# Loading x in five pieces, moving the constants behind it, and starting on one K tile at a time

## The chip, the cores and the metric

The kernel runs on one core of one Trainium2 chip. It is one program for five engines: TensorE (PE) multiplies, VectorE (DVE) and ScalarE (ACT) work on tiles, SyncE (SP) issues nearly all transfers, GpSimd (POOL) a few small ones. The metric is the device time of one execution in microseconds, the median of several; lower is better.

## The reference

A transformer of three blocks over 256 positions of width 2048, in float32. What matters here is its beginning: the first thing computed is the normed x times a wide matrix.

```python
def mixer_a(h, w_in, w_out):
    b, s, _ = h.shape
    q, k, v, g = jnp.split(h @ w_in, 4, axis=-1)          # w_in 2048 x 8192
    heads = lambda t: t.reshape(b, s, SB_HEADS, SB_HEAD_DIM)
    o = stick_breaking_attention(heads(q), heads(k), heads(v)).reshape(b, s, SB_WIDTH)
    return (o * jax.nn.silu(g)) @ w_out

def first_block(x, p, norm_pre, norm_post, w_in_a, w_out_a, ...):
    for i in range(N_A):
        out = mixer_a(rms_norm(x, norm_pre[i]), w_in_a[i], w_out_a[i])
        x = residual_update(x, out, norm_post[i], p[i], w_ple_proj[i], w_ple_gate[i])
    kv = shared_kv(x, kv_norm, w_dkv, kv_latent_norm, w_uk, w_uv, cos, sin)
    ...                                                    # a second mixer, then a third block with a wide feed-forward part
```

## The kernel before

**Products.** Every matrix product is computed with weights and activations split in two parts each, high and low, and three of the four partial products. A weight chunk of 128 x 1024 floats (two K tiles of 128 rows by 512 columns) is loaded into one of three buffers RAW (`NRAW`). ACT rounds it to WH (`split_hi`), DVE computes the rest, WL = RAW - WH (`split_lo`), into one of four buffers each (`NSPL`). The activations H hold the high part in 256 columns and the low part in the next 256. TensorE then makes for each tile of the chunk one product of 512 columns with WH and one of 256 columns with WL; this pair is the unit of the work, eight pairs to a chunk. The first group of products, `q0`, has 16 K tiles, so eight chunks, and each group is followed by its eviction from PSUM.

**The order.** A `Plan` writes one list of steps. `feed` adds a chunk: first the splits up to three chunks ahead (`self.splits(i + AHEAD - 1)`), then the first half of the chunk's products, one unit of the background queue, the second half, one unit of the foreground queue and one more of the background queue. The foreground queue begins with units that fetch x, the background queue holds the row sums of the norm and small set-up work. Every engine walks the one list and does its part of each step in order, so a step on which an engine waits holds back all that stands behind it on that engine.

**The beginning.** x lies in memory with positions as rows; XN holds it so in SBUF. `xfetch(c)` turns the feature tiles c and c+1: four transposes on TensorE into PSUM bank 4 or 5, then a copy on DVE to xT. `xgain(c)` makes H from xT: two ACTIVATEs on ACT for the high part, two SCALAR_TENSOR_TENSORs on DVE for the low part. `gain0` turns the gains of the norms, which both need. The list opens with `gain0`, `xfetch(0)`, `xfetch(2)`, `xgain(0)`, `xfetch(4)`, `xgain(2)`; the first chunk's products and splits come behind these.

**Transfers.** SP's queue has the identity (64 KB), then x in four parts of 512 KB with the first three weight chunks (512 KB each) between them, then one chunk at each `split_lo`, when the DVE has freed its RAW buffer. ACT's queue has the gains of the first norms (64 KB), the constants CS (640 KB) and NG (128 KB), all issued at the start. POOL's queue has p (256 KB) and small inputs, issued at the start as well. CS is first read by the row sum of the norm (`ones`), a background step.

Of the kernel before, what the change touches and what calls it, by code (L numbers as in the profile page):

```python
# [14 lines left out]
ACT = mybir.ActivationFunctionType  # L15
AX = mybir.AxisListType

P = 128
# [8 lines left out]
NRAW = 3  # L27
# [7 lines left out]
RESB = ((0, 1), (1, 1)) + tuple((c, 2) for c in range(2, KD, 2))  # L35
YPARTS = ((0, 0, 1024), (0, 1024, 2048), (1, 0, 1024), (1, 1024, 1536), (1, 1536, 2048))
APART = (("mixpost", 7),)
QBLOCKS = ((0, P), (P, 384))


class Signals:
# [8 lines left out]
    def ev(self, sem, *names, by=1):  # L50
        n = self.count.get(sem, 0) + by
        self.count[sem] = n
        for name in names:
            self.when[name] = (sem, n)
        return sem, by
# [4 lines left out]
    def at(self, *name):  # L60
        return self.when[name] if self.final else None
# [26 lines left out]
class Group:  # L88
# [18 lines left out]
    one: bool = False  # L107
    slow: bool = False
    late: bool = False
    k0: int = 0  # L110
    war: tuple = ()
    banks: list = field(default_factory=list)
    bank_war: dict = field(default_factory=dict)
    chunks: list = field(default_factory=list)
# [9 lines left out]
class Plan:  # L124
# [61 lines left out]

    def feed(self, g):

        ci = len(g.chunks) * g.per
        ks = g.kts[ci:ci + g.per]  # L190
        w = g.nt * P
        if g.view:
            parts = [p for j, k in enumerate(ks) for p in g.view(j, k)]
        else:
            parts = [(0, len(ks) * w, g.src[ks[0] * P:(ks[-1] + 1) * P, g.c0:g.c0 + w]
                      .rearrange("(c p) n -> p c n", p=P))]
        i = len(self.chunks)
        self.chunks.append((parts, len(ks) * w))
        g.chunks.append(i)
        self.splits(i + AHEAD - 1)  # L200
        for k in ks:
            self.need((*g.x, k))
        self.put("chunk", i, g.name, ci, ks, 0)
        self.turn(self.bg)
        self.put("chunk", i, g.name, ci, ks, 1)
        self.turn(self.fg)
        self.turn(self.bg)

    def rest(self, g):
        while len(g.chunks) * g.per < len(g.kts):  # L210
            self.feed(g)

    def dense(self, g, banks=None):
# [13 lines left out]
def build(nc, a, cst, onehot, gains, lams, out):  # L227
    ctx = ExitStack()
    with ctx:
# [79 lines left out]
        def sem(name):  # L309
# [9 lines left out]
                                                                            "dve_att", "small"))  # L319

        raw_in = [sem(f"raw_in{i}") for i in range(NRAW)]
        in_names = ["ident", "x0", "x1", "x2", "x3", "gain0", "cst", "neg", "p0", "gain1", "oh", "mr", "rb", "lm",
                    "bv", "p1", "rt", "grow"]
        landed = {n: sem(f"in_{n}") for n in in_names}
        out_done = sem("out_done")
# [15 lines left out]
        def ordered(total):  # L341
# [21 lines left out]
            def xfetch(c):  # L363
                return do("xfetch", c, makes=[("xcopy", c)], bank=[4 + c // 2 % 2],
                          frees=[(4 + c // 2 % 2, ("xcopy", c))])

            def xgain(c):
                return do("xgain", c, makes=[("h0", c), ("h0", c + 1)])
# [17 lines left out]
            xfetch(0)()  # L386
            xfetch(2)()
            xgain(0)()
            xfetch(4)()
            xgain(2)()  # L390
            units = [both(xfetch(c + 2), xgain(c)) if c + 2 < KD else xgain(c) for c in range(4, KD, 2)]
            units += [square("pre0", 0)]
            units += [both(square("pre0", i), addsq("pre0", i)) for i in range(1, 7)]
# [23 lines left out]
            def head(name, c0, dst, war, **kw):  # L417
                g = Group(name, w, c0, 4, K16, H, h, dst=dst, war=war, **kw)
                pl.dense(g)
                pl.evict(g)  # L420

            for j in range(4):
                s = j % 2
                if j >= 2:
                    pl.need(("o0", 4 * (j - 2) + 3))
                war = (("pv", "A", 2 * j - 3),) if j >= 2 else ()
                if j == 1:
                    pl.need(("p", 0))
                    war = (("lam",), ("in", "bv"), ("gain1",), ("consts",))
                norm = "pre0" if j else ""  # L430
                head(f"q{j}", 512 * j, qT[s], war, scale=P ** -0.5, norm=norm, late=not j)
                head(f"k{j}", D + 512 * j, kT[s], war, norm=norm, late=not j)
                pl.need(("rc", "pre0"))
                head(f"v{j}", 2 * D + 512 * j, Vn[s], war, natural=True, norm="pre0")
                if j == 0:
                    pl.put("late_scale", "q0", "pre0", False)
                    pl.put("late_scale", "k0", "pre0", False)
                pl.bg.append(att_a(2 * j))
                pl.bg.append(att_a(2 * j + 1))
                head(f"g{j}", 3 * D + 512 * j, gT[s], war, norm="pre0", silu=True)  # L440
                pl.made.add(("g", "A", j))
# [342 lines left out]
        def tensor_engine(e):  # L784
# [71 lines left out]
            for kind, *args in steps:  # L856
# [5 lines left out]
                elif kind == "xfetch":  # L862
                    c, war = args
                    b = 4 + c // 2 % 2
                    pe.wait_ge(at("in", f"x{c // 4}"), at(*war) if war else None)
                    for j in range(2):
                        for t in range(2):
                            m = tr(ps[:, b, j * S + t * P:j * S + (t + 1) * P], XN[:, t, (c + j) * P:(c + j + 1) * P])
# [130 lines left out]
        def scalar_engine(e):  # L999
# [25 lines left out]
            for kind, *args in steps:  # L1025
# [23 lines left out]
                elif kind == "nat":  # L1049
# [7 lines left out]
                    else:  # L1057
                        m = act(g.dst[:, :, :], ps[:, b:b + 2, :], ACT.Copy)
                    m.then_inc(*ev(copied, ("free", g.name, 0), ("ready", g.name, 0)))
                elif kind == "xgain":  # L1060
                    c, = args
                    ac.wait_ge(at("xcopy", c), at("gain0",))
# [170 lines left out]

        def scalar_loads(e):
            e.dma_start(GN[:, 0, :], gains[0:P, :]).then_inc(*ev(landed["gain0"], ("in", "gain0"), by=16))
            e.dma_start(CS[:, P:NCST], cst[:, P:NCST]).then_inc(*ev(landed["cst"], ("in", "cst"), by=16))
            e.dma_start(NG[:, :, :], cst[:, NCST:NCST + 2 * P].rearrange("p (a b) -> p a b", a=2)).then_inc(
                *ev(landed["neg"], ("in", "neg"), by=16))

        def vector_engine(e):
# [41 lines left out]
            for kind, *args in steps:  # L1284
# [39 lines left out]
                elif kind == "xfetch":  # L1324
                    c = args[0]
                    b = 4 + c // 2 % 2
                    dv.wait_ge(at("xt", c))
                    e.tensor_copy(tiles(xT, c), ps[:, b, :].rearrange("p (j s) -> p j s", j=2)).then_inc(
                        *ev(x_low, ("xcopy", c)))
                elif kind == "xgain":  # L1330
                    c, = args
                    dv.wait_ge(at("xhi", "h0", c), at("gain0",), at("xcopy", c))
# [310 lines left out]
        def sync_engine(e):  # L1643
# [12 lines left out]
                    e.dma_start(dst, src).then_inc(*ev(raw_in[slot], ("raw", i), by=16))  # L1656

            e.dma_start(CS[:, 0:P], cst[:, 0:P]).then_inc(*ev(landed["ident"], ("in", "ident"), by=16))
            for m in range(4):
                e.dma_start(XN[:, :, 512 * m:512 * m + 512], xr[:, :, 512 * m:512 * m + 512]).then_inc(  # L1660
                    *ev(landed[f"x{m}"], ("in", f"x{m}"), by=16))
                if m < NRAW:
                    load_chunk(m)
            for kind, *args in steps:
                if kind == "split_lo":
                    if args[0] + NRAW < len(chunks):
                        load_chunk(args[0] + NRAW)
                elif kind == "pload":
                    sp.wait_ge(at("tp", 0))
                    e.dma_start(PN[:, :, :], a["p"][1, 0].rearrange("(t p) d -> p t d", p=P)).then_inc(  # L1670
                        *ev(landed["p1"], ("in", "p1"), by=16))
# [5 lines left out]

        def gpsimd_engine(e):
            gp = Waits(e)
            e.dma_start(PN[:, :, :], a["p"][0, 0].rearrange("(t p) d -> p t d", p=P)).then_inc(  # L1680
                *ev(landed["p0"], ("in", "p0"), by=16))
            e.dma_start(GN[0:NROW2, 1, :], gains[P:P + NROW2, :]).then_inc(
# [107 lines left out]
```

## Time and profile before

| | us |
|---|---|
| median of 3 runs | 2262.48 (2262.12 to 2266.06) |
| the profiled execution, its device time | 2257.75 |
| its span in the trace | 2256.0 |
| TensorE busy in it | 2213.1 (98%) |
| VectorE busy | 1378.0 (61%) |
| ScalarE busy | 1155.6 (51%) |

The trace covers the profiled execution from its first instruction; 1.75 us of the device time lie outside it. Times in the views are microseconds from the start of the span. A view in order of time gives for each instruction its start, its duration, its line and, in brackets, how long its engine had been idle and what ended that.

### The profile page before, as it was taken

How to read it: one execution, taken by the hardware profiler on the slowest of the kernel's cores; microseconds unless marked ns; L12 is line 12 of the kernel's file. 1: busy time of each engine (PE TensorE's matmuls, PEld its weight loads, DVE VectorE, ACT ScalarE, POOL GpSimd, SP SyncE). 2: the span in 40 equal slices, each digit the busy share in tenths (PEclk: the TensorE clock that was granted, in tenths of full speed). 3: DMA queues.
4: the chain of work that ended last, by engine and by line, in shares of the span. 5: the costliest groups of instructions: out<-in, count | busy, mean ns of one | idle time of the engine just before them, and what ended most of it. 6: DMA issues, size and time to landing. Idle time of an engine off the chain costs nothing.

```text
span 2256.0 us, 29284 instructions
## 1 busy us (share of the span) xinstructions
PE 2213.1 (98%) x12076; PEld 1891.6 (84%) x12076; DVE 1378.0 (61%) x1731; ACT 1155.6 (51%) x1510; POOL 8.9 (0%) x20
## 2 busy tenths in 40 slices
PE   7999999999999999999999999989999999999997
PEld 6888888888888888888887888878888888888886
DVE  6555545557777565577657686577565544555644
ACT  5455454555665555566544443556444444444443
POOL 0000000000000000000000000000000000000000
PEclk9999999999999999999999999999999999999999
DMA  6555555455555444555654445545656556555654
GB/s 220 169 166 159 180 165 181 144 189 189 183 165 179 139 123 160 179 189 182 204 161 143 156 150 168 172 155 179 203 179 201 191 196 193 181 187 187 203 179 151
DMA packets 228677, 394.57 MB, mean 175 GB/s; under 512 B 24921, under 2 KB 50146, under 8 KB 228416
## 3 DMA queue, kind: packets, MB, share of 16 engines
q1 hardware_dynamic: 227312, 389.40, 53.7%
q0 software_dynamic: 800, 2.45, 0.3%
q8 instruction: 95, 1.56, 0.3%
q10 hardware_dynamic: 432, 0.85, 0.1%
q14 instruction: 38, 0.31, 0.0%
HBM read 390.55 MB, written 2.11 MB: 174 GB/s over the span
## 4 chain that ended last, share of the span: by engine, by line
PE 86%; DVE 6%; DMA 4%; ACT 3%; issue 1%; DVEq 0%; SPq 0%; ACTq 0%
PE ps L788 85%; DVE WL L1246 2%; ACT WH L1008 1%; DMA RAW<-in_w_out_b 1%; ACT T L1008 1%; PE ps L792 1%; DVE T L1246 1%; DMA RAW<-in_w_ple_gate 1%; ACT SQ L1008 1%; DMA RAW<-in_w_ple_proj 0%; DMA RAW<-in_w_out 0%; DMA XN<-in_x 0%; DMA RAW<-in_w_dkv 0%; DVE CT L1249 0%; DVE TMP L1246 0%
## 5 line engine op out<-in xcount | busy, mean ns | idle before, releaser
L1246 DVE TENSOR_TENSOR WL<-RAW,WH 128x1024 fp32r<-128x1024 f32 x734 | 890.0, 1222 | 499.3 <-ACT WH L1008 496.9
L1008 ACT ACTIVATE WH<-RAW 128x1024 fp32r<-128x1024 f32 x734 | 772.2, 1057 | 758.1 <-PE ps L788 334.1
L788 PE MATMUL ps<-H,WH 128*128 128x512 f32 x3152 | 1122.2, 400 | 9.7 <-DVE H L1249 4.8
L788 PE MATMUL ps<-H,WL 128*128 128x256 f32 x3152 | 885.9, 281 | 0.0
L788 PEld LDWEIGHTS ps<-H,WH 128*128 128x128 f32 x3152 | 594.6, 189 | 150.9 <-issue 5.2
L788 PEld LDWEIGHTS ps<-H,WL 128*128 128x128 f32 x3152 | 598.7, 190 | 0.8
L788 PE MATMUL ps<-O,WH 128*128 128x512 f32 x1344 | 478.6, 400 | 4.3 <-DVE O L1246 3.1
L788 PE MATMUL ps<-O,WL 128*128 128x256 f32 x1344 | 377.2, 281 | 0.0
L788 PEld LDWEIGHTS ps<-O,WH 128*128 128x128 f32 x1344 | 253.8, 189 | 68.2 <-issue 4.8
L788 PEld LDWEIGHTS ps<-O,WL 128*128 128x128 f32 x1344 | 255.1, 190 | 0.1
L788 PE MATMUL ps<-WH,ACTS 128*128 128x512 f32 x704 | 218.2, 390 | 0.0
L788 PEld LDWEIGHTS ps<-WH,ACTS 128*128 128x128 f32 x704 | 132.2, 188 | 27.4
L788 PE MATMUL ps<-WL,ACTS 128*128 128x512 f32 x352 | 137.1, 389 | 0.0
L788 PE MATMUL ps<-WH,H 128*128 128x512 f32 x384 | 122.0, 393 | 0.0
L788 PEld LDWEIGHTS ps<-WH,H 128*128 128x128 f32 x384 | 72.1, 188 | 15.7 <-issue 0.6
L788 PEld LDWEIGHTS ps<-WL,ACTS 128*128 128x128 f32 x352 | 66.1, 188 | 13.5
L788 PE MATMUL ps<-WL,H 128*128 128x512 f32 x192 | 74.8, 390 | 0.0
L1246 DVE TENSOR_TENSOR T<-ps,T 128x512 f32<-128x512 f32 x48 | 31.9, 689 | 58.6 <-ACT T L1008 44.0
L788 PE MATMUL ps<-CQ,WH 128*128 128x256 f32 (+1 forms) x224 | 58.3, 336 | 0.0
L1021 ACT ACTIVATE F<-ps,SM 128x128 f32<-128x128 f32 x64 | 26.0, 420 | 59.4 <-DVE SM L1253 59.4
L1246 DVE TENSOR_TENSOR ACC<-ACC,SQ 128x512 f32<-128x512 f32 x53 | 36.6, 690 | 25.1 <-ACT SQ L1008 24.9
L788 PE MATMUL ps<-CQ,WL 128*128 128x256 f32 x160 | 45.1, 282 | 0.0
(203 smaller groups left out, 1390.0 us busy)
## 6 DMA issues: line engine op xcount, KB each, us to landing
RAW<-in_w_in_a SPq DMA_DIRECT2D x128, 512.0 KB, 3.8
RAW<-in_w_in SPq DMA_DIRECT2D x96, 512.0 KB, 3.7
RAW<-in_w_gate SPq DMA_DIRECT2D x88, 512.0 KB, 4.4
RAW<-in_w_up SPq DMA_DIRECT2D x88, 512.0 KB, 4.4
RAW<-in_w_down SPq DMA_DIRECT2D x88, 512.0 KB, 4.6
RAW<-in_w_ple_gate SPq DMA_DIRECT2D x64, 512.0 KB, 4.5
RAW<-in_w_in_b SPq DMA_DIRECT2D x40, 512.0 KB, 3.6
RAW<-in_w_out_a SPq DMA_DIRECT2D x32, 512.0 KB, 4.1
```

The costliest lines, as they stand in the source:

```text
L788: return e.matmul(o, l, r, start=start, stop=True, skip_group_check=True)
L792: return e.transpose(o, i, idn)
L1008: return e.activation(o, i, f, **kw)
L1021: m = e.activation(F2[:, j, c0:c1], ps[:, b0 + j, c0:c1], ACT.Exp, bias=SM[:, 4 + cc:5 + cc], scale=scale, accum_out=SM[:, 8 + cc:9 + cc])
L1246: return e.tensor_tensor(o, x, y, op)
```

## The change

Five edits, all at the beginning of the program. (1) x is loaded in five pieces, of two, two, four, four and four feature tiles (`XPARTS`). (2) The first three pieces go between the first three weight chunks; the other two are issued behind the loads of chunks 3 and 4, at the first two `split_lo` steps. (3) CS and NG leave ACT's queue for POOL's, where they stand first, behind a wait for the last piece of x; so p and the small inputs wait for it too. (4) The first two chunks of `q0` hold one K tile each (`ones=2`), so the group has nine chunks. (5) The splits of chunk 0 and the high split of chunk 1 are put ahead of `xgain(2)` and `xfetch(4)`, which change places; from c = 4 on, the copy of `xfetch` to xT is made by ACT and not by DVE.

```diff
+XPARTS = ((0, 2), (2, 4), (4, 8), (8, 12), (12, 16))
...
-        ci = len(g.chunks) * g.per
-        ks = g.kts[ci:ci + g.per]
+        ci = g.fed
+        ks = g.kts[ci:ci + (1 if ci < g.ones else g.per)]
+        g.fed += len(ks)
...
             xgain(0)()
+            pl.splits(1)
+            xgain(2)()
             xfetch(4)()
-            xgain(2)()
...
+                elif kind == "xfetch" and args[0] >= 4:
+                    c = args[0]
+                    ac.wait_ge(at("xt", c))
+                    act(tiles(xT, c), ps[:, 4 + c // 2 % 2, :].rearrange("p (j s) -> p j s", j=2), ACT.Copy).then_inc(
+                        *ev(x_high, ("xcopy", c)))
...
         def scalar_loads(e):
             e.dma_start(GN[:, 0, :], gains[0:P, :]).then_inc(*ev(landed["gain0"], ("in", "gain0"), by=16))
-            e.dma_start(CS[:, P:NCST], cst[:, P:NCST]).then_inc(*ev(landed["cst"], ("in", "cst"), by=16))
-            e.dma_start(NG[:, :, :], cst[:, NCST:NCST + 2 * P].rearrange("p (a b) -> p a b", a=2)).then_inc(
-                *ev(landed["neg"], ("in", "neg"), by=16))
...
-            for m in range(4):
-                e.dma_start(XN[:, :, 512 * m:512 * m + 512], xr[:, :, 512 * m:512 * m + 512]).then_inc(
-                    *ev(landed[f"x{m}"], ("in", f"x{m}"), by=16))
-                if m < NRAW:
-                    load_chunk(m)
+            for m in range(NRAW):
+                load_x(m)
+                load_chunk(m)
             for kind, *args in steps:
                 if kind == "split_lo":
                     if args[0] + NRAW < len(chunks):
                         load_chunk(args[0] + NRAW)
+                    if NRAW + args[0] < len(XPARTS):
+                        load_x(NRAW + args[0])
...
         def gpsimd_engine(e):
             gp = Waits(e)
+            gp.wait_ge(at("in", "x4"))
+            e.dma_start(CS[:, P:NCST], cst[:, P:NCST]).then_inc(*ev(landed["cst"], ("in", "cst"), by=16))
+            e.dma_start(NG[:, :, :], cst[:, NCST:NCST + 2 * P].rearrange("p (a b) -> p a b", a=2)).then_inc(
+                *ev(landed["neg"], ("in", "neg"), by=16))
```

SP's queue from the start of the program, before (CS is here the identity alone, XN is x, RAW a weight chunk):

```order
L1658 DMA CS<-cst 128x128
L1660 DMA XN<-in_x 128x2x512
L1656 DMA RAW<-in_w_in_a 128x2x512
L1660 DMA XN<-in_x 128x2x512
L1656 DMA RAW<-in_w_in_a 128x2x512
L1660 DMA XN<-in_x 128x2x512
L1656 DMA RAW<-in_w_in_a 128x2x512
L1660 DMA XN<-in_x 128x2x512
L1656 DMA RAW<-in_w_in_a 128x2x512 x125
```

And the same place after the change:

```order
L1668 DMA CS<-cst 128x128
L1671 DMA XN<-in_x 128x2x256
L1666 DMA RAW<-in_w_in_a 128x512
L1671 DMA XN<-in_x 128x2x256
L1666 DMA RAW<-in_w_in_a 128x512
L1671 DMA XN<-in_x 128x2x512
L1666 DMA RAW<-in_w_in_a 128x2x512 x2
L1671 DMA XN<-in_x 128x2x512
L1666 DMA RAW<-in_w_in_a 128x2x512
L1671 DMA XN<-in_x 128x2x512
L1666 DMA RAW<-in_w_in_a 128x2x512 x124
```

Tiles 4 to 7 of x came with the second x transfer of 512 KB, behind one of x and one chunk of 512 KB each (and all of tiles 0 to 3 came with the first); now they are the third x transfer, behind four transfers of 256 KB. Of the two chunks in a row behind it, the second is the first load that waits for a `split_lo`; the fourth and the fifth piece of x stand behind it and behind its successor.

The DVE from the first copy of x on, before (xT is x turned, H the activations, WL the low parts of a chunk):

```order
L1328 COPY xT<-ps 128x512 x2
L1249 SCALAR_TENSOR_TENSOR H<-xT,GAIN,H 128x256 x2
L1328 COPY xT<-ps 128x512
L1249 SCALAR_TENSOR_TENSOR H<-xT,GAIN,H 128x256 x2
L1246 TENSOR_TENSOR WL<-RAW,WH 128x1024 x3
L1328 COPY xT<-ps 128x512
L1249 SCALAR_TENSOR_TENSOR H<-xT,GAIN,H 128x256 x2
L1246 TENSOR_TENSOR WL<-RAW,WH 128x1024
```

And after the change:

```order
L1338 COPY xT<-ps 128x512 x2
L1258 SCALAR_TENSOR_TENSOR H<-xT,GAIN,H 128x256 x2
L1255 TENSOR_TENSOR WL<-RAW,WH 128x512
L1258 SCALAR_TENSOR_TENSOR H<-xT,GAIN,H 128x256 x2
L1255 TENSOR_TENSOR WL<-RAW,WH 128x512
L1255 TENSOR_TENSOR WL<-RAW,WH 128x1024
L1258 SCALAR_TENSOR_TENSOR H<-xT,GAIN,H 128x256 x2
L1255 TENSOR_TENSOR WL<-RAW,WH 128x1024
```

The first WL stood behind the third copy and four SCALAR_TENSOR_TENSORs; now it stands behind two copies and two of them, and is half as large. All later copies are gone from the DVE.

ACT from its table load on, after the change (before, it had four ACTIVATEs of H, four of WH at 128x1024, then H and WH in turn):

```order
L1015 ACT_TABLE_LOAD
L1015 ACTIVATE H<-xT,GAIN 128x256 x2
L1015 ACTIVATE WH<-RAW 128x512 x2
L1015 ACTIVATE H<-xT,GAIN 128x256 x2
L1015 ACTIVATE xT<-ps 128x512
L1015 ACTIVATE WH<-RAW 128x1024 x2
L1015 ACTIVATE xT<-ps 128x512
L1015 ACTIVATE H<-xT,GAIN 128x256 x2
L1015 ACTIVATE WH<-RAW 128x1024
```

The second WH of 128x1024 is chunk 3, and the copy of tile 6 to xT and the H made from it stand behind it.

On TensorE the 12 transposes of tiles 0 to 5 stay ahead of the first product. Behind them stood 16 products (one chunk) and four transposes; now 8 products, four transposes (tile 6), 8 products, four transposes (tile 8), then 16 products to four transposes as before. The background steps stand one chunk earlier against the products.

## Rows read from the trace of the kernel before

**Rows 1.** The page: engines' busy time, and the chain by engine.

```profile
PE 2213.1 (98%) x12076; PEld 1891.6 (84%) x12076; DVE 1378.0 (61%) x1731; ACT 1155.6 (51%) x1510; POOL 8.9 (0%) x20
...
PE 86%; DVE 6%; DMA 4%; ACT 3%; issue 1%; DVEq 0%; SPq 0%; ACTq 0%
```

**Rows 2.** Chain that ended last, first 40 us: start, duration, what, count.

```profile
2.16 9.72 DMA XN<-in_x
...
11.92 1.13 PE ps L792 x4
...
13.68 0.87 DVE H L1249 x2
14.55 1.15 DVE WL L1246
...
15.74 5.25 PE ps L788 x16
21.00 0.44 PE ps L792 x4
21.43 2.78 PE ps L788 x16
```

**Rows 3.** Transfers by time of issue: size, microseconds from issue to landing.

```profile
CS<-cst SPq DMA_DIRECT2D x1, 64.0 KB, 2.2
...
XN<-in_x SPq DMA_DIRECT2D x1, 512.0 KB, 6.6
...
XN<-in_x SPq DMA_DIRECT2D x1, 512.0 KB, 12.2
...
RAW<-in_w_in_a SPq DMA_DIRECT2D x1, 512.0 KB, 3.5
```

**Rows 4.** Stretches: busy PE, PEld, DVE, ACT, POOL; then clock, DMA share, GB/s.

```profile
0.00:2.25 2.25, 0.00 (x0) 0.00 (x0) 0.06 (x1) 0.00 (x0) 1.19 (x6) 1.00 0.11 30
2.25:4.50 2.25, 0.45 (x1) 0.18 (x1) 0.29 (x1) 0.43 (x1) 2.25 (x5) 1.00 0.96 266
4.50:6.75 2.25, 0.00 (x0) 0.00 (x0) 0.00 (x0) 0.85 (x1) 0.13 (x1) 1.00 0.96 335
6.75:9.00 2.25, 1.22 (x6) 1.23 (x7) 0.07 (x1) 0.00 (x0) 0.00 (x0) 1.00 1.03 346
...
13.50:15.75 2.25, 0.01 (x1) 0.01 (x1) 2.25 (x5) 0.82 (x1) 0.00 (x0) 1.00 1.05 386
...
16.00:60.00 44.00, 44.00 (x249) 38.65 (x250) 32.03 (x42) 26.50 (x38) 0.00 (x0) 1.00 0.60 191
```

**Rows 5.** ACT and DVE in order of time.

```profile
4.07 1.28 ACT L1008 ACT_TABLE_LOAD   x1 [4.07 <-DVE GAIN L1323]
...
9.66 1.76 ACT L1008 ACTIVATE H<-xT,GAIN 128x256 fp32r<-128x256 f32 x4 [4.31 <-DVE xT L1328]
11.32 1.04 ACT L1008 ACTIVATE WH<-RAW 128x1024 fp32r<-128x1024 f32 x1
...
42.22 1.13 ACT L1008 ACTIVATE qT<-ps 128x512 f32<-128x512 f32 x2
...
13.07 0.69 DVE L1328 COPY xT<-ps 128x512 f32<-128x512 f32 x1 [1.59 <-PE ps L792]
...
17.06 1.23 DVE L1246 TENSOR_TENSOR WL<-RAW,WH 128x1024 fp32r<-128x1024 f32 x1 [0.24 <-ACT WH L1008]
```

**Rows 6.** TensorE in order of time.

```profile
7.78 1.97 PE L792 MATMUL ps<-CS,XN 128*128 128x128 f32 x8 [4.12 <-DMA XN<-in_x]
...
20.17 0.41 PE L788 MATMUL ps<-H,WL 128*128 128x256 f32 x1
20.39 0.49 PE L788 MATMUL ps<-H,WH 128*128 128x512 f32 x1
...
61.97 1.02 PE L788 MATMUL ps<-ACC,CS 128*128 128x256 f32 x4
...
67.87 0.27 PE L792 MATMUL ps<-CS,GN 57*128 57x57 f32 x1 [0.45 <-DVE RC L1349]
```

**Rows 7.** The page: transfers of one weight, size, median microseconds to landing.

```profile
RAW<-in_w_down SPq DMA_DIRECT2D x88, 512.0 KB, 4.6
```

More of the change, by code:

```diff
@@ L109 @@
     late: bool = False
+    ones: int = 0
     k0: int = 0
     war: tuple = ()
+    fed: int = 0
     banks: list = field(default_factory=list)
@@ L209, in rest @@
     def rest(self, g):
-        while len(g.chunks) * g.per < len(g.kts):
+        while g.fed < len(g.kts):
             self.feed(g)
@@ L321, in build @@
         raw_in = [sem(f"raw_in{i}") for i in range(NRAW)]
-        in_names = ["ident", "x0", "x1", "x2", "x3", "gain0", "cst", "neg", "p0", "gain1", "oh", "mr", "rb", "lm",
+        in_names = ["ident", "x0", "x1", "x2", "x3", "x4", "gain0", "cst", "neg", "p0", "gain1", "oh", "mr", "rb", "lm",
                     "bv", "p1", "rt", "grow"]
@@ L430, in ordered @@
                 norm = "pre0" if j else ""
-                head(f"q{j}", 512 * j, qT[s], war, scale=P ** -0.5, norm=norm, late=not j)
+                head(f"q{j}", 512 * j, qT[s], war, scale=P ** -0.5, norm=norm, late=not j,
+                     ones=0 if j else 2)
                 head(f"k{j}", D + 512 * j, kT[s], war, norm=norm, late=not j)
@@ L864, in tensor_engine @@
                     b = 4 + c // 2 % 2
-                    pe.wait_ge(at("in", f"x{c // 4}"), at(*war) if war else None)
+                    part = next(m for m, (c0, c1) in enumerate(XPARTS) if c0 <= c < c1)
+                    pe.wait_ge(at("in", f"x{part}"), at(*war) if war else None)
                     for j in range(2):
@@ L1326, in vector_engine @@
                     b = 4 + c // 2 % 2
-                    dv.wait_ge(at("xt", c))
-                    e.tensor_copy(tiles(xT, c), ps[:, b, :].rearrange("p (j s) -> p j s", j=2)).then_inc(
-                        *ev(x_low, ("xcopy", c)))
+                    if c < 4:
+                        dv.wait_ge(at("xt", c))
+                        e.tensor_copy(tiles(xT, c), ps[:, b, :].rearrange("p (j s) -> p j s", j=2)).then_inc(
+                            *ev(x_low, ("xcopy", c)))
                 elif kind == "xgain":
@@ L1658, in sync_engine, with load_x @@
             e.dma_start(CS[:, 0:P], cst[:, 0:P]).then_inc(*ev(landed["ident"], ("in", "ident"), by=16))
-            for m in range(4):
-                e.dma_start(XN[:, :, 512 * m:512 * m + 512], xr[:, :, 512 * m:512 * m + 512]).then_inc(
+            def load_x(m):
+                c0, c1 = XPARTS[m]
+                e.dma_start(XN[:, :, P * c0:P * c1], xr[:, :, P * c0:P * c1]).then_inc(
                     *ev(landed[f"x{m}"], ("in", f"x{m}"), by=16))
-                if m < NRAW:
-                    load_chunk(m)
+            for m in range(NRAW):
+                load_x(m)
+                load_chunk(m)
             for kind, *args in steps:
```

## The prediction

> **What bounds the kernel.** First the page: TensorE is busy 2213 of 2256 us and makes 86% of the chain that ended last [rows 1]. A change that adds no product can only shorten what lies before or between TensorE's products. Then the chain of the first 40 us, to see what lies before them: it goes through one transfer of x (from its issue at 2.16 to its landing at 11.88), four transposes, a copy and two SCALAR_TENSOR_TENSORs on the DVE, the first WL, and reaches the first product at 15.74 [rows 2]. From there it stays on TensorE, and the stretches of busy time say the same: from 16 to 60 us it is busy in 44.00 of 44.00 us [rows 4]. So the beginning is worth about 15.7 us of start and nothing is lost directly behind it: an earlier first product moves all that follows by as much, if the stream then stays whole. The question is when the first product starts after the change, and whether its supply lasts.
>
> **The transfers.** The first part of x (512 KB, issued 1.18) takes 6.6 us to land, at 7.78, while a chunk issued into empty queues at 15.71 takes 3.5 [rows 3]. The first one shares the 16 engines with CS, NG and p. I read the moved bytes from the stretches: 30 GB/s for 2.25 us are 67 KB, then 266 GB/s brings 666 KB by 4.5 us, 335 brings 1.42 MB by 6.75, then 346 [rows 4]. The fourth part of x, issued at 5.06, lands at 17.3 [rows 3], when all the first loads (x 2.10, chunks 1.57, CS, NG, gains, p and the small ones some 1.27 MB: 4.94 MB) are down; the stretches reach 4.94 MB at about 16.2, so a landing lags its bytes by about 1.1 us (an estimate from these rows). The change leaves in front: identity and gains 0.13 MB, pieces and chunks of 0.26, then 0.52 each. Cumulated: first piece 0.39, chunk 0 0.66, second piece 0.92, chunk 1 1.18, third piece 1.70, chunk 2 2.23 MB. On the curve of the trace plus 1.1 us they land at 4.6, 5.6, 6.4, 7.1, 8.7 and 10.2 us.
>
> **The start, step by step.** TensorE: 8 transposes took 1.97 us [rows 6], four with their handing over 1.13 [rows 2]. Tiles 0 and 1 are turned at 4.6 to 5.7, tiles 2 and 3 at 6.4 to 7.5, tiles 4 and 5 at 8.7 to 9.85. ACT, whose table load ends at 5.35 as before [rows 5], makes the high part of tiles 0 and 1 in half of 1.76, after the DVE's first copy (0.65): done by 7.3; WH of half a chunk in about 0.55 (half of 1.04 with its fixed part), by 7.85. DVE: second copy 7.5 to 8.15 (0.69, about 0.65 where the next follows), low parts 0.87, first WL half of 1.23, so about 0.62: 9.65. Here the DVE no longer waits for tiles 4 and 5, as it did before for 1.59 us ahead of the copy at 13.07 [rows 5]. Transposes (9.85) and WL (9.65) end together, so the first product starts at **9.9 us instead of 15.74: 5.8 us earlier**. Neither half of the edit gives it alone: fewer bytes without the new order would leave WL behind the copy of tile 4.
>
> **Bounds of this term.** If from 2.25 us on the bytes flow at the 386 GB/s of the last stretch [rows 4], the third piece lands at 2.25 + 4.4 + 1.1 = 7.8 and WL is ready at 9.0: gain 6.7. If they flow at 266, as in the first full stretch, which pieces with rows of half the length may bring, it lands at 9.7, the product starts at 10.85: gain 4.9. I take the curve between them, because it is the trace's own. The Trainium skill has a rule that speaks against small pieces ("DMA: Bandwidth & Descriptors", on fixed cost and batching): transfers carry about 2 us of fixed cost and want to be 1 MiB. Paid in series by four pieces of 256 KB this would be an estimated 8 us and the whole gain; the trace does not agree, for its part: from the landing of the second part of x at 11.88 [rows 2] to that of the fourth at 17.3 [rows 3] four transfers came down in 5.4 us, 1.35 each, so the fixed part overlaps.
>
> **TensorE's level.** The granted clock reads 1.00 everywhere [rows 4], but the first 16 products take 5.25 us and the next 2.78 [rows 2]: the former run at 1.2 GHz, the latter at 2.4. The turn comes between the products at 20.17 and 20.39 [rows 6], 4.6 us after the first. After the change the same is paid from 9.9 to 14.5: eight products (2.6), four transposes (1.1), three products. Cost of the change: nothing, bounds -0.5 (earlier turn because transposes run right ahead of the products) and +1 (a later one).
>
> **The supply behind the start.** Chunk 3 is the first load that waits: its buffer is free when WL of chunk 0 is done, 9.65. It lands after 3.5, at 13.2 [rows 3], the fourth piece 1.35 later (four transfers came down in the 5.4 us between 11.88 and 17.3), 14.6, the fifth 2.7 later still, chunks 4 and 5 among them at 16 and 18.7. TensorE needs the fourth piece for tile 8 after chunk 1: 9.9 + 2.6 + 1.1 + 1.9 = 15.5. Slack 0.9. It needs chunk 3 after 16 products more and twice 0.44 of transposes: 15.5 + 0.44 + 2.8 + 0.44 = 19.1. ACT is in front: WH 13.2 to 14.3, copy of tiles 6 and 7 now on ACT, 0.6 by the eviction of the same size (1.13 for two) [rows 5], high parts 0.9: 15.8; then DVE 0.87 and 1.22: WL at 17.9. Slack 1.2. Chunk 4 and on have more: ACT has 1.04 + 0.88 + 0.6 = 2.5 and the DVE 2.1 per 3.25 us of TensorE (16 products and four transposes). So the copy on ACT costs nothing as long as ACT does not wait over 0.7 us in each period. Bounds: 0 to 1.5 us lost.
>
> **Constants.** CS is first read at 61.97 [rows 6]. After the fifth piece (17.3) POOL issues it; 1.2 MB at the rates above are down before 27 us, even at 150 GB/s left beside the chunks. That takes nothing. They share the engines with chunks 5 and 6, a delay of up to 1.5 us on a chunk whose slack is about that. The background steps stand one chunk earlier; the copy RC, for which TensorE waits 0.45 us ahead of the gain transposes [rows 6], now stands before the eviction of `k0`: between -0.45 and +0.45, I take 0.
>
> **Sum.** 2257.75 - 5.8 - 0 + 0 = 2251.95 for an execution like the profiled one (span 2256.0 to 2250.2). The median of the runs is 4.73 above the profiled execution; with the same distance the time is 2262.48 - 5.8 = **2256.7 us**. Its own range: gain 4.9 to 7.2, 2255.3 to 2257.6.
>
> **Rivals.** *The supply breaks (A).* In flight between 10.2 and 13.2 there is nothing: the queue is empty just where TensorE starts, since chunk 3 waits for WL 0. Had the chunk and the fourth piece landed 1.2 us later (88 chunks of w_down have a median of 4.6 us, 1.1 more than the 3.5 I use [rows 7]), TensorE would wait 0.3 us for tile 8; a chunk 6 beside the constants could add 1.5, with the slack gone. For: slacks of 0.9 and 1.2 on sums of ten terms. Against: later periods have more. It keeps 3.8: 2258.7.
>
> *The transfers don't come sooner (B).* The first piece is bound by something else than its company. Then it lands near 7.1 (7.78 less the 0.7 us of its own missing half), the third piece 4.1 behind, as the curve has it, and the product starts at 12.4: gain 3.3, 2259.2. Against: identity and gains land at 2.9 in 2.2 us [rows 3].
>
> *TensorE stays low: slower (C).* The stream now begins with 8, 4, 8, 4 instructions instead of 16; if it halts between them for x or WL, the level of 1.2 GHz lasts. Place: chunks 0 to 6. Price: 5.25 - 2.8 = 2.45 us per 16 products [rows 2]. It decides from 5.8 / 2.45 = 2.4 chunks more at the low level; measurably slower from 4.2. Through the whole x stage, five chunks: -5.8 + 12.3 = +6.5, 2269.0. The Trainium skill describes such a course ("TensorE: Matmul & The Clock Gate", on thin work that waits for each next slice); by it the loss comes with every halt. Against: my sum shows no halt.
>
> *The change does nothing (D):* the queue of SP was not what held the start. The chain contradicts it; gain 0 to 1, 2262.
>
> **Chances.** Likeliest case 0.70, A 0.12, B 0.09, C 0.05, D 0.04. A difference can be told from none at 0.2%, 4.5 us. The likeliest case gives faster in nearly all of its range (0.68 of 0.70), A in a third (0.04), B in a fifth (0.02); C is slower in 0.04. Faster 0.74, same 0.22, slower 0.04. The range of 8 in 10 goes from the best start with the earlier turn and a luckier run (2253.7) to the gains of A and B and little more: 2260.5.
>
> **What would show it.** In the profile after: first product between 9.0 and 10.9 us, right behind transposes of XN and the first WL of 128x512; the first piece landing 3.4 us after issue and the third by 8.7; TensorE busy from there with no idle over 0.5 us up to 60 us; the change of level 4 to 5 us behind the first product; the first read of CS near 56 us; span near 2250. I am wrong in the start if the third piece lands after 10, in the supply if TensorE's idle before H or XN between 14 and 30 us sums to over 1 us, and in the whole if the span beyond 70 us changes by over 1 us.

## The result and the profile after

| | before | after |
|---|---|---|
| median | 2264.59 us (22 runs, 2257.58 to 2268.61) | 2259.86 us (22 runs, 2256.02 to 2267.41) |
| profiled span | 2256.0 us | 2257.9 us |

The ratio is 0.9982, 95% interval 0.9974 to 0.9990: faster by 0.18%, about 4.1 us (4.7 between the medians). The forecast was a gain of 5.8 us and a median of 2256.7, with 0.74 on a gain of over 0.2%; the measured 0.18% lies just under that bound, and 2259.86 lies outside the range of the likeliest case (2255.3 to 2257.6), though inside the range of 8 in 10 (2253.7 to 2260.5). The profiled span went the other way, 1.9 us longer, and that has to be explained as well.

The start first. TensorE in order of time, after (what each row waited for stands in brackets):

```profile
4.24 1.11 PE L798 MATMUL ps<-CS,XN 128*128 128x128 f32 x4 [0.69 <-DMA XN<-in_x]
6.04 1.12 PE L798 MATMUL ps<-CS,XN 128*128 128x128 f32 x4 [0.69 <-DMA XN<-in_x]
9.50 1.11 PE L798 MATMUL ps<-CS,XN 128*128 128x128 f32 x4 [2.34 <-DMA XN<-in_x]
10.27 0.78 PE L794 MATMUL ps<-H,WH 128*128 128x512 f32 x1
...
31.59 0.50 PE L794 MATMUL ps<-H,WH 128*128 128x512 f32 x1 [0.41 <-DVE WL L1255]
...
40.62 0.50 PE L794 MATMUL ps<-H,WH 128*128 128x512 f32 x1 [1.70 <-DVE qT L1255]
```

The first product stands at 10.27 instead of 15.74 [rows 2], 5.5 us sooner, right behind the transposes of the third piece. Then two waits that the trace before does not have: 0.41 us for the WL of chunk 7, and 1.70 us for the eviction of `q0`, which frees the PSUM banks that `k0` wants next. The stretches confirm it, beside 44.00 of 44.00 in [rows 4]:

```profile
16.00:60.00 44.00, 41.88 (x243) 36.33 (x242) 29.29 (x40) 28.88 (x44) 4.46 (x8) 1.00 0.68 217
```

As a mark behind this part I take the four transposes of p, the same instructions in every version. They start at 78.52 before and here:

```profile
74.74 0.60 PE L798 MATMUL ps<-CS,PN 128*128 128x128 f32 x4
```

3.8 us sooner. So of 5.5 us at the start about 1.7 net are gone by the mark. 3.8 agrees with the medians, but it is one trace; a second trace of the same kernel (below) has 1.5, and the interval of the ratio, 0.0010 to 0.0026 of 2265 us, reaches from 2.3 to 5.9 us. The chain over the same stretch shows through what it ran (start, duration, what):

```profile
24.28 5.37 DMA RAW<-in_w_in_a
...
29.68 0.03 ACT WH L1015
...
30.64 0.90 ACT H L1015 x2
...
31.57 0.88 DVE H L1258 x2
32.45 1.15 DVE WL L1255
...
33.61 4.03 DMA RAW<-in_w_in_a
...
37.66 1.06 ACT WH L1015
38.72 0.53 ACT SQ L1015
...
39.27 0.69 DVE ACC L1255
39.97 0.61 DVE qT L1255
...
40.62 21.94 PE ps L794 x124
```

Read it backwards: TensorE at 40.62 waited for the sum qT on the DVE; that stood behind the sum ACC, a square and the WH of chunk 11 on ACT; that waited for its weights, issued only at 33.61, when WL of chunk 8 was done; and that WL was late because chunk 8, issued at 24.28, took 5.4 us to land. What it landed beside is the other engine's queue:

```profile
18.87 0.68 POOL L1696 DMA_DIRECT2D CS<-cst  x1 [18.43 <-DMA XN<-in_x]
...
20.08 0.75 POOL L1699 DMA_DIRECT2D PN<-in_p  x1
```

**Behind the mark.** From the mark to the end of the span it is 2177.5 us before and 2183.2 after; in a second trace of the same changed kernel (below) 2178.1; over the fourteen traces of this study, in which the instructions there are the same, 2177.5 to 2185.3. The trace before is the shortest of all. Two traces of one kernel differ there by 5.1 us, so the profiled spans alone say nothing on the change. Nor does the change lose anything lasting behind the mark: in each of the seven kernels that have 10 to 22 runs, the gain by the ratio (4.1 us here, 3.2 to 7.0 in the others) is at least that at the mark of its trace. The sign that I had set for this, a span beyond 70 us that changes by over 1 us, was of no use, since it changes by more between two executions of one kernel.

### The profile page after: what moved, and what is told of

Same layout as the page of the kernel before. It is cut to its first block, busy times and chain, and to the rows that moved or that the text cites. A ratio compares the mean times of both kernels' runs of the same rounds, so it can differ in the third digit from the quotient of the medians.

```text
span 2257.9 us, 29286 instructions
## 1 busy us (share of the span) xinstructions
PE 2214.0 (98%) x12076; PEld 1887.8 (84%) x12076; DVE 1375.1 (61%) x1726; ACT 1159.0 (51%) x1517; POOL 10.0 (0%) x22
## 3 DMA queue, kind: packets, MB, share of 16 engines
HBM read 390.55 MB, written 2.11 MB: 174 GB/s over the span
## 4 chain that ended last, share of the span: by engine, by line
PE 85%; DVE 7%; DMA 4%; ACT 3%; issue 1%; SPq 0%; DVEq 0%; ACTq 0%
PE ps L794 84%; DVE WL L1255 2%; DMA RAW<-in_w_ple_gate 1%; ACT WH L1015 1%; DMA RAW<-in_w_in_a 1%; DMA RAW<-in_w_out 1%; PE ps L798 1%; DVE T L1255 1%; DMA RAW<-in_w_out_b 1%; ACT T L1015 1%; DMA RAW<-in_w_dkv 1%; DMA RAW<-in_w_in 0%; ACT SQ L1015 0%; DVE H L1258 0%; DVE CT L1258 0%
## 5 line engine op out<-in xcount | busy, mean ns | idle before, releaser
L1255 DVE TENSOR_TENSOR WL<-RAW,WH 128x1024 fp32r<-128x1024 f32 (+1 forms) x735 | 890.4, 1221 | 499.5 <-ACT WH L1015 495.4
L1015 ACT ACTIVATE WH<-RAW 128x1024 fp32r<-128x1024 f32 (+1 forms) x735 | 773.0, 1057 | 758.1 <-PE ps L794 337.9
L1255 DVE TENSOR_TENSOR TMPG<-ps,TMPG 128x512 f32<-128x512 f32 x30 | 20.6, 691 | 40.3 <-ACT TMPG L1015 40.3
```

Of the source, the lines that this page charges most:

```text
L1015: return e.activation(o, i, f, **kw)
L1255: return e.tensor_tensor(o, x, y, op)
```

## The experiments

The mark (start of the transposes of p) in every trace, in us, and how long TensorE waited between 30 and 45 us. Each row is one trace. The two of the changed kernel differ by 2.3 us at the mark, so a difference of that size between two rows means something only where a wait accounts for it:

| kernel | first product | mark | sooner than before | waits |
|---|---|---|---|---|
| before | 15.74 | 78.52 | | none |
| after | 10.27 | 74.74 | 3.8 | 0.41, 1.70 |
| after, second trace | 10.31 | 77.05 | 1.5 | 0.67, 1.83 |
| constants later | 10.18 | 73.56 | 5.0 | 1.24 |
| two K tiles in each chunk | 11.58 | 76.15 | 2.4 | 0.84, 0.38 |
| copies on DVE | 10.33 | 77.77 | 0.8 | 0.63, 2.10 |
| constants first | 13.12 | 78.12 | 0.4 | 1.74 |
| before, order alone | 12.97 | 75.59 | 2.9 | none |
| before, constants alone | 12.48 | 76.13 | 2.4 | none |
| constants later, eviction sooner | 10.49 | 72.91 | 5.6 | none |
| the same, tile 4 behind chunk 0 | 9.38 | 74.54 | 4.0 | 2.04 at 20.3 |
| the same, third piece sooner | 10.62 | 73.75 | 4.8 | none |
| after, eviction sooner | 10.27 | 75.67 | 2.9 | 0.71, 1.70 |
| after, eviction ahead of the split | 9.78 | 74.51 | 4.0 | 1.10, 0.35 |

Ratios to before are given where there are ten runs or more; the others (two K tiles in each chunk, copies on the DVE, constants first, before with one part alone, and the second trace) have one execution each. The intervals of all ratios overlap, so no time here shows one variant of the changed kernel to be faster than another; what tells them apart is the waits.

**Constants later.**

```diff
-            gp.wait_ge(at("in", "x4"))
+            gp.wait_ge(at("used", 8))
```

> The changed kernel, but GpSimd issues the constants and small inputs only when the last chunk of the first group has been used (about 38 us) instead of behind the fifth piece of x (18.9 us). Theory S (the 1.2 MB of constants beside chunks 7 and 8 make these late: 5.5 and 5.4 us to land instead of about 4, and the lateness runs on through WL, the freed buffers and chunk 11 into the eviction of q0): the two idle times of TensorE at 31.6 (0.41) and 40.6 us (1.70) go, the gain on the kernel before at 60 us of the program rises from 3.2 to 5 or more. Rival T (the extra chunk and the later preload leave too little lead in any case): both idle times stay within 0.3 us of what they are. Time: S 1 to 2 us less than the changed kernel, T the same.

Measured: the first wait is gone, the second is 1.24; ratio to before 0.9969 (0.9957 to 0.9981), medians 2255.58 and 2262.73. Chunk 7, issued in the same place of the program, lands in 3.6 us (first line) and not in 5.5 as in the changed kernel (second line):

```profile
RAW<-in_w_in_a SPq DMA_DIRECT2D x1, 512.0 KB, 3.6
...
RAW<-in_w_in_a SPq DMA_DIRECT2D x1, 512.0 KB, 5.5
```

Both theories hold a part: against the first trace of the changed kernel the constants cost 1.2 us of the mark and 0.9 us of waits, and a wait of 1.24 us is there without them. The ratio is not distinguishable from that of the changed kernel.

**Two K tiles in each chunk.**

```diff
-                     ones=0 if j else 2)
+                     ones=0)
```

> The changed kernel with two K tiles in each chunk (eight chunks in the first group again). Theory S: 0.5 MB more stand ahead of the third piece of x, so it lands about 1.4 us later (10.9) and the first product starts at about 11.7 instead of 10.3; the idle times at 31.6 and 40.6 stay or shrink little. Theory T: the first product is as late, but the two idle times (2.1 us together) go, since each load carries a whole chunk and the lead is larger; then the net is no loss.

The start is 1.3 us later, as expected: the second piece of x lands behind a whole chunk (its transposes start at 7.76 instead of 6.04) and the first WL is a whole one. The waits shrink from 2.11 to 1.22 us, which speaks for a part of theory T, but the first is another wait than before. TensorE waits 0.84 us for H of two tiles of x, which stands on ACT behind the WH of a chunk that landed in 6.5 us beside the constants. Net it loses 1.4 us against the first trace of the changed kernel and gains 0.9 against the second: no verdict on which is better.

**Copies on the DVE.**

```diff
-                elif kind == "xfetch" and args[0] >= 4:
+                elif kind == "xfetch" and args[0] >= 99:
...
-                    if c < 4:
+                    if c < 99:
```

> The changed kernel with all copies of x to xT on VectorE again. If the copy on ACT is one of the causes of the idle times at 31.6 and 40.6 us (theory T), they shrink by over 0.5 us together; by theory S ACT has room (it waits for weights 2.2 us at a time) and they change by under 0.3. The copy of tiles 4 and 5 stands ahead of the second WL on VectorE: chunk 1 is ready about 11.9 instead of 10.7, before TensorE wants it at 13.5, so the start is the same within 0.2 us.

Start the same. The waits did not shrink (0.63 and 2.10). This does not clear the copy on ACT, because chunk 7 took 7.8 us to land here (6.6 in the second trace of the changed kernel). WH and WL of chunk 7, in the changed kernel and here:

```profile
27.14 1.06 ACT L1015 ACTIVATE WH<-RAW 128x1024 fp32r<-128x1024 f32 x1 [2.19 <-DMA RAW<-in_w_in_a]
30.32 1.22 DVE L1255 TENSOR_TENSOR WL<-RAW,WH 128x1024 fp32r<-128x1024 f32 x1
...
28.35 1.06 ACT L1015 ACTIVATE WH<-RAW 128x1024 fp32r<-128x1024 f32 x1 [3.95 <-DMA RAW<-in_w_in_a]
31.04 1.22 DVE L1255 TENSOR_TENSOR WL<-RAW,WH 128x1024 fp32r<-128x1024 f32 x1
```

From the chunk's landing to the start of its WL it is 3.2 us with the copy on ACT and 2.7 without, so the copy costs about 0.5 us on that path. The prediction let it cost nothing as long as ACT waits at most 0.7 us in each period, and here ACT waits 2.19 us for chunk 7 (first line). How the waits would be with equal landings is open. The mark is 3.0 us later than in the first trace of the changed kernel, of which start and waits explain 0.7, and the rows behind the second wait say where most of the rest went:

```profile
41.74 0.61 PE L794 MATMUL ps<-H,WH 128*128 128x512 f32 x1 [2.10 <-DVE qT L1255]
42.15 0.41 PE L794 MATMUL ps<-H,WL 128*128 128x256 f32 x1
42.37 0.63 PE L794 MATMUL ps<-H,WH 128*128 128x512 f32 x1
```

0.63 and 0.41 are the durations of the first products of the program (1.2 GHz), 0.40 and 0.28 those of the level they had before the wait (2.4 GHz). The wait cost 2.1 us and what came behind it, the fall of the level above all, 1.8 more (counted on the starts of the same products in this trace and in that before).

**Constants first.**

```diff
             e.dma_start(GN[:, 0, :], gains[0:P, :]).then_inc(*ev(landed["gain0"], ("in", "gain0"), by=16))
+            e.dma_start(CS[:, P:NCST], cst[:, P:NCST]).then_inc(*ev(landed["cst"], ("in", "cst"), by=16))
...
-            gp.wait_ge(at("in", "x4"))
```

> The changed kernel with the constants issued by ACT at the start again and p and the small inputs by GpSimd at the start. The 1.2 MB again share the engines with x: at 350 GB/s they cost up to 3.4 us, the third piece lands at 12 to 13 us instead of 9.46 and the first product starts at 12.7 to 13.7. By theory S the later supply is clean and the idle times at 31.6 and 40.6 are gone: net loss against the changed kernel 0.5 to 1.5 us at 60 us of the program. By theory T the idle times stay and the loss is 2.5 to 3.5 us.

The start is at 13.12: 2.9 us later than after the change, inside the expected range. The first wait is gone, the second is 1.74 with no constants in flight, and tile 8 is 1.22 us late at 18.87. Theory S alone expected none: a short lead is enough for the second wait. The loss against the first trace of the changed kernel, 3.4 us at the mark, is near what theory T had (2.5 to 3.5).

**Before with the order alone, and with the constants alone.**

```diff
+            pl.splits(1)
+            xgain(2)()
             xfetch(4)()
-            xgain(2)()
```

> The kernel before with one part of the change alone: the splits of chunk 0 and the high split of chunk 1 ahead of the gains and the fetch of tiles 4 and 5, which change places; loads and chunks as before. By the prediction's step (neither half alone): the second part of x still lands at 11.9, TensorE still turns tiles 4 and 5 ahead of the first product, so that product starts right behind the transposes at about 12.8 to 13.0 instead of 15.74, a gain of 2.8; WL of chunk 0 is ready at about 13.6 if H and RAW are in order, which makes it 13.7 and a gain of 2.0. If the order alone gave nothing, the start would stay at 15.7.

```diff
         def gpsimd_engine(e):
             gp = Waits(e)
+            gp.wait_ge(at("in", "x3"))
+            e.dma_start(CS[:, P:NCST], cst[:, P:NCST]).then_inc(*ev(landed["cst"], ("in", "cst"), by=16))
```

(and both constant loads taken from ACT's queue; p and the small inputs wait with them, as in the change)

> The kernel before with one part of the change alone: constants, p and small inputs issued by GpSimd behind the last part of x. The 1.2 MB leave the front, worth up to 3.4 us at 350 GB/s: the first part of x lands at about 5.5, the second at 8.3 to 8.8 instead of 11.88, the first product at 12.2 to 12.8: a gain of 3 to 3.5 at 20 us of the program. The constants then share the engines with chunks 4 to 6, at a time when three chunks are in hand: theory S+T (a wait arises only if the lead is short as well) says no idle time over 0.3 us up to 60 us.

```profile
12.97 0.80 PE L789 MATMUL ps<-H,WH 128*128 128x512 f32 x1 [0.16 <-DVE WL L1247]
```

and

```profile
12.48 0.79 PE L788 MATMUL ps<-H,WH 128*128 128x512 f32 x1 [2.71 <-DVE WL L1243]
```

2.8 and 3.3 us sooner, each by itself; together 6.0, beside 5.5 for the whole change. In the second one the product still waits 2.71 us for the WL that stands behind the copy of tile 4, as it does before, yet all of it comes sooner. Neither has a wait between 30 and 45 us. Both still load x and three whole chunks ahead of the products; that this lead is the reason was not tested by itself.

What the five pieces and the chunks of one K tile add to the start was not measured: no run has order and constants together without them. An estimate from the trace of the constants alone says that it is little: without the copy of tiles 4 and 5 and the H of tiles 2 and 3 in front, WL of chunk 0 could start when H and WH are done, at about 9.6, and 1.2 us of WL give a start near 10.9. The whole change has 10.27, and 11.58 with its pieces but two K tiles in each chunk.

```profile
7.66 1.76 ACT L1008 ACTIVATE H<-xT,GAIN 128x256 fp32r<-128x256 f32 x4 [2.44 <-DVE xT L1325]
8.60 0.88 DVE L1246 SCALAR_TENSOR_TENSOR H<-xT,GAIN,H 128x256 fp32r<-128x256 f32 x2
```

**Eviction sooner.** With constants late and with them in place:

```diff
         self.put("chunk", i, g.name, ci, ks, 1)
+        if g.name == "q0" and g.fed == len(g.kts):
+            return
         self.turn(self.fg)
...
                 pl.evict(g)
+                if name == "q0":
+                    pl.turn(pl.fg)
+                    pl.turn(pl.bg)
```

> The changed kernel with the constants issued when the last chunk of q0 has been used, and with the eviction of q0 put ahead of the square and the sum that stood before it in the same step. Theory: TensorE waits at 39 to 41 us for a PSUM bank because the eviction stands behind the high split of chunk 11 and a square on ACT (0.6) and a sum on VectorE (0.7). Ahead of them it ends about 1.2 us earlier: the idle time of 1.24 us falls under 0.3, the gain on the kernel before at 60 us of the program rises from 4.4 to 5.4 or more. Rival: something else holds the bank and the idle time stays over 1.

> The changed kernel with one thing more: the eviction of q0 ahead of the square and the sum of the same step; constants at their place behind the fifth piece of x. Theory: the two causes of the lost 2.1 us are separate. The idle time near 31.6 (late chunk 7, constants) stays at about 0.4; that near 40.6 falls by about 1.2 to at most 0.6. Gain on the kernel before at 60 us of the program 4.3 to 4.9, between the changed kernel (3.2) and the one with both (5.0). Rival: with late chunks the high split of chunk 11 alone holds the eviction, and the idle time stays over 1.2.

With constants late no wait is left and the mark is 5.6 us sooner than before; ratio 0.9973 (0.9960 to 0.9986), 2257.09 and 2263.60 us, which is no shorter time than with the constants late alone. With the constants in place the rival was right: 1.70 us remain, ratio 0.9986 (0.9973 to 0.9999). ACT there:

```profile
39.23 1.06 ACT L1020 ACTIVATE WH<-RAW 128x1024 fp32r<-128x1024 f32 x1 [1.48 <-DMA RAW<-in_w_in_a]
40.20 1.07 ACT L1020 ACTIVATE qT<-ps 128x512 f32<-128x512 f32 x2
```

The square no longer stands between them, but the WH of chunk 11 does, and it waits for its weights.

**Eviction ahead of the split.** On top of the last one, the high split of chunk 11 behind the eviction, the low split of chunk 10 left in place:

```diff
-        self.splits(i + AHEAD - 1)
+        hold = g.name == "q0" and g.fed == len(g.kts)
+        if hold:
+            self.put("split_lo", self.split_lo)
+            self.split_lo += 1
+        else:
+            self.splits(i + AHEAD - 1)
...
                 if name == "q0":
+                    pl.splits(pl.last_chunk()[1] + AHEAD - 1)
```

> The changed kernel with the eviction of q0 ahead of the square and the sum, and now also ahead of the high split of chunk 11; constants at their place behind the fifth piece of x. Theory: with late chunks it is the high split of chunk 11, waiting for its weights, that stands between TensorE and the free bank. Ahead of it the eviction starts when the products of the first banks are done, and the idle time of 1.7 to 1.8 us near 41 us falls under 0.3; the 0.4 to 0.7 near 32 stays. Gain on the kernel before at 60 us of the program 4.4 to 5.0 without any move of the constants. Rival: the idle time stays, then the bank is held by something else.

```profile
32.32 0.50 PE L805 MATMUL ps<-H,WH 128*128 128x512 f32 x1 [1.10 <-DVE WL L1266]
40.01 0.51 PE L805 MATMUL ps<-H,WH 128*128 128x512 f32 x1 [0.35 <-DVE qT L1266]
```

The second wait falls from 1.70 to 0.35. TensorE is ready for the bank at 39.7 here and at 39.9 with the eviction sooner, so it is the bank that comes free sooner. The first is larger, 1.10, since TensorE started at 9.78 and chunk 7 took 7.0 us to land beside the constants. So the gain at the mark is 4.0 and not the 4.4 or more that I expected. Ratio 0.9978 (0.9966 to 0.9990).

**Two tries at an earlier start,** both on the kernel with constants late and eviction sooner:

```diff
-            xfetch(4)()
-            units = [both(xfetch(c + 2), xgain(c)) if c + 2 < KD else xgain(c) for c in range(4, KD, 2)]
+            units = [xfetch(4)] + [both(xfetch(c + 2), xgain(c)) if c + 2 < KD else xgain(c) for c in range(4, KD, 2)]
```

> The kernel of the run before it in this list (constants late, eviction of q0 first), and the fetch of tiles 4 and 5 moved behind the first chunk's products, in the foreground queue. If the third piece of x sets the start (it lands at 9.4, WL of chunk 0 is ready at 9.3 and TensorE could begin there), the first product starts at 9.3 to 9.4 instead of 10.2, and at 60 us the gain rises by 0.5 to 0.9 more. If the lead of the weights is what counts, an idle time of the same size appears by 45 us and the gain at 60 us stays.

```diff
-            for m in range(NRAW):
-                load_x(m)
-                load_chunk(m)
+            load_x(0)
+            load_chunk(0)
+            load_x(1)
+            load_x(2)
+            load_chunk(1)
+            load_chunk(2)
```

> The kernel with constants late and eviction of q0 ahead of the square and the sum, and on SyncE's queue the third piece of x ahead of chunk 1 instead of behind it. If the third piece sets the start, it lands about 0.7 us sooner (8.7) and the first product starts at 9.5 to 9.6 instead of 10.2 to 10.5; WL of chunk 0 (9.3 to 9.6) would be next. Chunk 1 lands at 8.7 to 9.4 and holds back ACT by up to 1.3 us (its high split stands ahead of the gains of tiles 2 and 3), but TensorE wants it only at 12.8. Gain at 60 us 5.4 to 5.8 instead of 5.0 if the supply holds, unchanged if the later lead eats it.

The first started at 9.38, as expected, but the gain at the mark fell from 5.6 to 4.0 us, since it lost more at chunk 3:

```profile
20.31 0.47 PE L798 MATMUL ps<-H,WH 128*128 128x512 f32 x1 [2.04 <-DVE H L1262]
```

The tiles of x come one unit later, and H of tiles 4 and 5 is not ready. Ratio 0.9981 (0.9971 to 0.9991). The second turned tiles 4 and 5 at 8.68, but WL of chunk 0 came at 10.6, so its start was 10.62, no sooner, for an expected 9.5 to 9.6; the second piece of x landed late (its transposes at 7.34 instead of 6.04). One trace does not show whether the third piece beside it did that. Ratio 0.9973 (0.9960 to 0.9986).

**The changed kernel again.**

> The changed kernel once more, unchanged, for a second trace. Theory: start at 10.2 to 10.4 us and idle times near 31.6 and 40.6 of 0.3 to 0.7 and 1.5 to 2.1 us as in the first; the gain on the trace before at 120 us within 0.5 of 3.8 us if TensorE keeps its level, about 2 less if a longer wait for the bank drops it to 1.2 GHz. Behind 500 us it differs from the first trace by 1 to 3 us through landings of weights; a rival would have the same loss of 5.7 us between 480 and 1750 us as in the first, which would make that a consequence of the change.

```profile
41.35 0.50 PE L794 MATMUL ps<-H,WH 128*128 128x512 f32 x1 [1.83 <-DVE qT L1255]
...
42.76 0.63 PE L794 MATMUL ps<-H,WH 128*128 128x512 f32 x1
```

Start and waits repeat. But here TensorE fell to 1.2 GHz behind the wait of 1.83 us (0.63 for what took 0.40), until 45.6, which cost 1.8 us beyond the wait. And at the start it reached 2.4 GHz about a microsecond later than in the first trace, worth another 0.5. So the mark is 1.5 us sooner than before instead of 3.8. Behind the mark this trace loses 0.6 us against the trace before, the first one 5.7: no consequence of the change.

## Why the prediction was off

- **What bounds, and that a sooner start moves all that follows: held.** The mark moves by the start less the waits, within 0.9 us, in all traces but the two in which the level fell (1.5 and 1.9 us less).
- **The start: held in size.** Forecast 5.8 us (9.9), measured 5.5 (10.27). The pieces landed at 4.2, 6.0 and 9.46 us for 4.6, 6.4 and 8.7. The first two were sooner, the third late: the curve of the moved bytes was taken from a time with three queues at work and pieces of 512 KB. The stretch from 4.50 to 6.75 moved 269 GB/s (first line; 285 in the second trace) where [rows 4] has 335. That is the lower bound I had named (266), and it came true for this stretch only. Neither the single queue nor the small pieces do it alone: the same stretch has 367 GB/s with the constants alone moved, which leaves one queue with pieces of 512 KB (second line), and 365 with the constants first, which has the small pieces beside other queues (third line).

```profile
4.50:6.75 2.25, 1.56 (x8) 1.16 (x7) 0.69 (x1) 1.38 (x3) 0.00 (x0) 1.00 0.89 269
...
4.50:6.75 2.25, 0.97 (x5) 0.97 (x6) 0.00 (x0) 0.72 (x1) 0.00 (x0) 1.00 1.03 367
...
4.50:6.75 2.25, 0.08 (x1) 0.08 (x2) 0.00 (x0) 0.85 (x1) 0.13 (x1) 1.00 1.00 365
```

  The WL of chunk 0 was ready at 9.28 (forecast 9.65), so the third piece alone set the start.
- **"Neither half of the edit gives it alone" needs care.** Neither gave all of it, but each gave about half, 2.8 and 3.3 us, and their sum is the whole and a little more.
- **TensorE's level at the start: better than taken in the first trace.** The turn came 3.2 us behind the first product instead of 4.6, worth 0.8 us by the starts of the same products; the bound was -0.5. In the second trace it came 4.2 us behind, so most of this term is luck of one execution.
- **The supply: here the prediction failed.** The term was taken as 0 with bounds 0 to 1.5, and it measured 0.41 + 1.70 = 2.1 us, 2.5 in the second trace. Two things were missed. First, the slacks were worked out for the fourth piece and chunk 3 only, and "chunk 4 and on have more" was not worked out at all. A buffer is refilled when a WL is done, so a late chunk delays the load three chunks on; and the loads of chunks 7 and 8 fell on the constants, landing in 5.5 and 5.4 us (6.6 and 5.1 in the second trace). I had written "a delay of up to 1.5 us on a chunk whose slack is about that", and then counted nothing for it. Even ahead of the constants the loads ran about 1.1 us behind the forecast: chunk 4 was there at 17.2 for 16, chunk 5 at 19.9 for 18.7, the fifth piece at 18.4 for 17.3. Second, no wait for a bank was in the sum. The eviction of `q0` stands behind the high split three chunks ahead; before the change it is done just in time (the first half of the sum qT ends at about 43.6, and TensorE passes at 43.94 without a wait), so it had some 0.3 us of slack to lose. My sign for a broken supply, idle time before H or XN between 14 and 30 us, looked at too early a stretch: there was none there, and the waits came at 31.6 and 40.6. I listed the waits for weights and tiles, and not what else TensorE waits for, which is PSUM.
- **RC: 0 taken, +0.5 measured.** The wait of 0.45 us [rows 6] is gone in every version with nine chunks but the one that fetches tile 4 behind chunk 0; it lay inside the bounds.
- **The sum.** By the starts of the same products in both traces: 5.5 at the start, +0.8 for the level, -0.6 and -1.9 for the two waits with the restart behind each, +0.5 for RC, and -0.5 in small pieces spread from 20 to 45 us: 3.8, the mark. Rival A, the broken supply, is what happened, at another place than I had put it (chunk 11 and a bank, not tile 8), and it was given 0.12. That the first trace keeps 3.8 us at the mark, as I had priced it, is chance: the price was worked out from a wait for tile 8, and the second trace keeps 1.5.
- **Rival C, the lower level,** did not come at the start, where I had put it, but its mechanism is real: see below.

What stays open: when a wait lowers the level, and in how many of the 22 executions TensorE falls to 1.2 GHz behind the bank wait. One of two traces of the changed kernel shows it. The scatter behind the mark was not explained, only shown to be there in all versions.

## What to carry to other kernels

When a start is moved forward in a stream that is fed by a ring of buffers, work out the slack of each later load up to the first eviction, not of the first ones only: the lead that the late start had built up paid for things nobody counted. Deferred transfers do not vanish, they meet the stream later; here they lengthened the loads of chunks 7 and 8 when issued at 18.9 us and made no wait for weights when issued at 37. And where an eviction frees banks that the next group wants, keep it ahead of any instruction that may wait for a transfer; here the high split put behind it took a further 1.35 us off that wait, though the time of the kernel does not show it beyond its interval.

## What the hardware showed

A wait of about 2 us in TensorE's stream can cost nearly twice its length. Waits of 1.70, 1.70, 1.74 and 2.04 us left the level at 2.4 GHz. Those of 1.83 and 2.10 us were followed by some 3.5 us at 1.2 GHz (products of 512 columns took 0.63 us for 0.40), and each cost 1.8 us beyond the wait, where the wait of 1.70 us in the changed kernel cost 0.2 beyond it. So in these six cases the length of the wait alone does not decide it. The Trainium skill ("TensorE: Matmul & The Clock Gate", section "HAM oscillation — how this bites in real kernels") describes a kernel whose TensorE falls back to the lower clock at each wait for its next slice of data. Two traces here show such a fall, and the other four waits of about this size passed without one.

The granted clock shows the fall, if the stretch is short enough. This is 43 to 44 us in the second trace of the changed kernel, with 0.50 in the third column from the end:

```profile
43.00:44.00 1.00, 1.00 (x4) 0.81 (x4) 1.00 (x3) 0.30 (x1) 0.00 (x0) 0.50 0.00 0
```

At the beginning of the program it does not: it reads 1.00 there [rows 4], while the products take 0.63 us. That level has to be read from the durations.

Chunks 7 and 8, 512 KB each, took 3.6 to 4.5 us to land with the constants issued later (four traces), and 5.0 to 7.8 us beside the 1.2 MB on GpSimd's queue (five traces). But a second queue is not the only thing that lengthens a load: the one issued at 44.0 us in the changed kernel took 5.5 us with nothing but the stream's own loads, issued 1.7 us before it and 1.8 us behind it.
